# The list of rows for the first expert step made by itself, and one expert load held until those rows have landed

## The chip, the cores and the metric

The kernel runs on one core of a Trainium2 chip. The metric is the device time of one execution in microseconds (us), over several runs. A core has five engines that run side by side and wait for each other through semaphores: TensorE (PE in the profile; its weight loads are PEld), VectorE (DVE), ScalarE (ACT), GpSimd (POOL) and SyncE (SP). SP here issues loads; ACT issues stores; POOL issues the gathers of rows by index. Each of the three has a DMA queue of its own, and the 16 DMA engines serve them all.

## The reference

One step of a backbone of two layers over 640 tokens (128 of context, 512 latent), width 1024. Each layer mixes tokens (pooling beside latent attention), adds the result to x, normalises it to h2, and then runs a mixture of 16 experts on h2:

```
scores = sigmoid(t @ router_w)                    # 640 x 16
best   = the group of 4 experts with the highest sum of its two best
idx    = the two best experts inside that group; wts = their scores / their sum
act    = silu(t @ w_gate[e]) * (t @ w_up[e]) * gate[t, e]
out    = sum over e of act @ w_down[e]            # added to x, times a gate row
```

Every token goes to two experts, so there are 1280 pairs of token and expert per layer. An expert has 3 MB of weights (w_gate and w_up 1024 x 256, w_down 256 x 1024).

## The kernel before

**Steps.** The pairs of an expert are cut into chunks of 64 rows, and a step of the expert loop takes two chunks, 128 rows. Expert 0 always gets two chunks at least, so step 0 is expert 0 alone. How many steps there are follows from the counts (`n_more`, `fin`); layer 0 runs 14 here and layer 1 runs 15. Expert weights go through a ring of five buffers (`wring`); expert e stands in slot (e + 1) % 5. The first chunk's weights are read from the ring; the second chunk's are first copied by ACT and DVE (`half_weights`) into buffers of their own (`half_gu`, `half_d`), during the step before.

**How the lists come about.** At the end of attention's output projection the router's choice stands as a mask (`mask16`, 640 x 16). PE sums it (L1049 to L1055): for each token and expert its position among that expert's tokens (`pos`), and the totals (`tot`). DVE turns these into chunk counts and starts (L2123 to L2125), into a slot for each of the 1280 pairs (L2127 to L2132), and the slot into row and step (L2133 to L2136). Two comparisons against tables give one-hot matrices (`onep` over 128 rows, L2141, in two halves; `oneb` over steps, times the token number). PE multiplies them (ten products, L1060), which leaves in PSUM the token number for each row and step; DVE copies it into `idx` (L2145). Then DVE finds which chunk belongs to which expert, the last step of each expert (`fin`), the number of steps and the ring slots (L2147 to L2156), and the gates (L2184 to L2195).

**What waits for what.** POOL's `gather(0)` (L1611) waits for the stores of h2 to DRAM (`h_st`, issued by ACT at L1378) and for `idx`. PE fills the time with products that nobody reads (`stay_awake`, L678), reads the number of steps (L1066), waits for the rows (`moe_in`), transposes them (`turn_rows`, L1074); ACT (L1414) and DVE (L2165) copy the halves of the transposed rows out of PSUM. Then come the step's products: gate and up (L1104), activation on ACT (L1436) and DVE (L2232), its transposes (L1119) with those of the next step's rows between, and the down products (L1138). `gather(b)` for the next step waits until the former rows are transposed (`b_t`), and on POOL it stood behind the reading of the step count (`r_fin`).

**SP's order in this stage.** SP issues in the order of its program and stands at each wait: load_expert(0); load_expert(1) once the projection's buffers are free; the gate rows (L549); then, once the router's products are done (`r_pt`), load_expert(2); then it waits for x, the gates (`r_gate`), the slots (`r_slot`) and the landing of the first rows (`moe_in`), and issues experts 3 and 4; from expert 5 on each load waits until the last step of the expert five before it is done (`expert_done`).

**Names.** `link(...)` records a DVE operation and waits for its end before the next. `ts`, `tt`, `stt` and `red` are DVE operations with a scalar, with a tensor, with both, and a sum or maximum along a row. `value_load` reads a number from memory into a register of the engine. `L(s)` is what semaphore s counted in earlier layers.

Of the kernel before, what the change touches and what calls it, by code (L numbers as in the profile page):

```python
# [88 lines left out]
def constants():  # L89
# [42 lines left out]
    half("row", np.tile(i[None, :], (P, 1)))  # L132
# [12 lines left out]
def step_kernel(nc, x_prompt, x_sample, cache_ckv, cache_krope, c, c_ctx, ada_w, ada_b, norm1_g, norm2_g, w_in, pool_w,  # L145
# [3 lines left out]
    with es:  # L149
# [171 lines left out]
        is_ctx1 = big[:, 35760:35761]  # L321
        slot_p = big[:, rt + 2690:rt + 2695].bitcast(F16)
# [10 lines left out]
        lim = big[:, 37406:37408]  # L333
# [70 lines left out]
        def lsem(name, count):  # L404
# [8 lines left out]
        r_one, r_gate = lsem("r_one", 2), lsem("r_gate", 1)  # L413
# [19 lines left out]
        r_mask, r_tot, r_pe1, r_idx, r_slot, r_fin = (lsem(n, 1) for n in (  # L433
            "r_mask", "r_tot", "r_pe1", "r_idx", "r_slot", "r_fin"))
# [22 lines left out]
        def _(sp):  # L457
# [71 lines left out]
            for l in range(DEPTH):  # L529
# [72 lines left out]
                sp.wait_ge(r_pt, L(r_pt) + NT)  # L602
                load_expert(2)
# [3 lines left out]
                sp.wait_ge(moe_in[l], 16)  # L607
# [25 lines left out]
        def _(pe):  # L633
# [69 lines left out]
            for l in range(DEPTH):  # L703
# [351 lines left out]
                m.then_inc(r_tot, 1)  # L1055
                stay_awake(a7, 4)
                for j in range(2 * NT):
                    if j % NT == 0:
                        pe.wait_ge(r_one, L(r_one) + j // NT + 1)
                    m = mm(pair[1][:, 0:NSTEP], onep[:, j, :], oneb[:, j, :], start=(j == 0), stop=(j == 2 * NT - 1))  # L1060
                m.then_inc(r_pe1, 1)
                stay_awake(a7, 4)
                pe.wait_ge(r_slot, L(r_slot) + 1)
                pe.wait_ge(r_fin, L(r_fin) + 1)
                n_more = pe.value_load(n_more_s[0:1, 0:1], min_val=NSTEP_MIN - 1, max_val=NSTEP - 1)
# [25 lines left out]
                def step(n, last):  # L1091
# [24 lines left out]
                    gate_up(tb5, DE).then_inc(gu_mm, 1)  # L1116
                    def turn_act(k):
# [27 lines left out]
                step(0, False)  # L1145
# [11 lines left out]
        def _(act):  # L1157
# [19 lines left out]
            for l in range(DEPTH):  # L1177
# [293 lines left out]
                for part in range(2):  # L1471
                    f(pieces(half_gu)[:, :, part, :], pieces(wring[:, slot_of(0), 0:4096])[:, :, part, :], ACT.Copy)\
                        .then_inc(w_a, 1)
                act.wait_ge(y_fill, 16 * (NSTEP - NSTEP_MIN))
# [3 lines left out]
                rows_copy(1)  # L1478
# [7 lines left out]
        def _(pool):  # L1486
# [4 lines left out]
            for l in range(DEPTH):  # L1491
# [125 lines left out]
                gather(0)  # L1617
                pool.wait_ge(r_fin, L(r_fin) + 1)
                n_steps = pool.value_load(fin[0:1, NE - 1:NE], min_val=NSTEP_MIN, max_val=NSTEP)
                for b in range(1, NSTEP):  # L1620
# [44 lines left out]
        def _(ve):  # L1665
# [69 lines left out]
            for l in range(DEPTH):  # L1735
# [384 lines left out]
                select(3, 3, NT).then_inc(r_mask, 1)  # L2120
                ve.wait_ge(r_tot, L(r_tot) + 1)
                tot = pair[0][:, NT * NE:(NT + 1) * NE]
                link(tt(least, bc(tot, NTOK // CH), k_("least").rearrange("p (e k) -> p e k", k=NTOK // CH), ALU.is_gt))  # L2123
                link(red(nb, least, AX.X, ALU.add))
                link(v.tensor_tensor_scan(startx[:, 1:NE + 1], k_("ones")[:, 0:NE], nb, 0.0, ALU.mult, ALU.add))  # L2125
# [163 lines left out]
```

## Time and profile before

| | us |
|---|---|
| median of 3 runs (lowest, highest) | 1125.5 (1125.39, 1127.5) |
| the profiled execution | 1123.37 |
| its span, first to last instruction | 1121.6 |
| PE busy | 1067.8 (95%) |
| DVE busy | 570.0 (51%) |
| ACT busy | 388.7 (35%) |
| POOL busy | 205.3 (18%) |

The span is that of the profiled execution; what its time has beyond it is start and end. Busy shares are averages over stages with different limits, so they don't say where time can be had: the chain that ended last does. It follows the last instruction back to what released it, and so on to the start. The expert stage runs from 391.6 to some 562 us in layer 0 and from 917.7 to some 1091 us in layer 1.

### The profile page before, as it was taken

What the parts mean: (1) busy time and instruction counts of PE and PEld (TensorE: products, weight loads), DVE (VectorE), ACT (ScalarE), POOL (GpSimd) and SP (SyncE); (2) the same over time, 40 slices, a digit from 0 to 9 for tenths busy, and PEclk for the clock granted to TensorE, in tenths of its full rate; (3) what the DMA queues carried; (4) which work ended last, traced back from release to release, by engine and by line L of the source; (5) the groups of instructions that cost most, each with busy time, mean ns of one, the idle gap of its engine ahead of it and who ended that gap; (6) DMA issues with size and microseconds to landing.
All of it is one profiled execution on the core that took longest, in us unless ns stands there. A gap on an engine that the chain in (4) does not pass through costs nothing.

```text
span 1121.6 us, 17957 instructions
## 1 busy us (share of the span) xinstructions
PE 1067.8 (95%) x5920; PEld 591.2 (53%) x5921; DVE 570.0 (51%) x1219; ACT 388.7 (35%) x800; POOL 205.3 (18%) x313
## 2 busy tenths in 40 slices
PE   4999999999999899999999999899999989999997
PEld 1666564555544365555446665555644445555552
DVE  0344554665336744444574545476723664544557
ACT  0323233444211244444333222454511124444540
POOL 0133465000000100100062435800000011001003
PEclk9999999999999999999999999999999999999999
DMA  9940016658801899969981000558530399999917
GB/s 350 358 135 1 1 41 228 224 210 315 291 38 50 306 378 379 379 228 359 362 275 55 1 0 1 189 192 285 211 131 38 125 318 378 382 358 351 332 75 282
DMA packets 129064, 241.47 MB, mean 215 GB/s; under 512 B 12304, under 2 KB 92192, under 8 KB 122864
## 3 DMA queue, kind: packets, MB, share of 16 engines
q1 hardware_dynamic: 115904, 194.83, 49.6%
q0 software_dynamic: 7056, 25.69, 6.3%
q10 hardware_dynamic: 6048, 20.22, 4.5%
q8 instruction: 32, 0.52, 0.2%
q14 instruction: 24, 0.20, 0.1%
HBM read 213.63 MB, written 27.10 MB: 215 GB/s over the span
## 4 chain that ended last, share of the span: by engine, by line
PE 81%; DMA 8%; issue 3%; DVE 3%; SPq 2%; POOL 2%; ACT 1%; DVEq 1%; POOLq 0%; ACTq 0%
PE bank L1104 16%; PE pair L1030 12%; PE pair L751 8%; PE pair L1138 7%; PE pair L766 6%; DMA big<-ada_w 5%; PE pair L884 4%; PE pair L783 3%; PE bank L800 3%; PE bank L920 3%; PE bank L661 3%; PE pair L1074 2%; PE bank L899 2%; PE bank L735 2%; DMA big<-w_down 1%
## 5 line engine op out<-in xcount | busy, mean ns | idle before, releaser
L1104 PE MATMUL bank<-big,actT 128*64 (+1 forms) x928 | 206.3, 380 | 4.2 <-ACT actT L1414 1.9
L1104 PE MATMUL bank<-actT 128*64 128x256 f32 x928 | 206.5, 381 | 0.0
L1104 PEld LDWEIGHTS bank<-big,actT 128*64 128x64 f32 x928 | 124.7, 137 | 84.9 <-issue 27.8
L1030 PE MATMUL pair<-big,actT 128*128 128x512 f32 x320 | 142.7, 598 | 0.0
L1104 PEld LDWEIGHTS bank<-actT 128*64 128x64 f32 x928 | 124.7, 137 | 0.0
L1138 PE MATMUL pair<-big 128*64 (+1 forms) x464 | 106.0, 598 | 0.7 <-ACT big L1439 0.7
L1030 PEld LDWEIGHTS pair<-big,actT 128*128 128x128 f32 x320 | 59.0, 190 | 67.8 <-issue 67.6
L751 PE MATMUL pair<-big,actT 128*128 128x384 f32 (+1 forms) x320 | 93.7, 447 | 0.2 <-ACT actT L1187 0.2
L1955 DVE TENSOR_REDUCE mx<-pair 128x1 f32<-128x640 f32 x64 | 52.7, 823 | 72.4 <-PE pair L885 72.3
L1611 POOL DMA_INDIRECT big<-h_rows,big x29 | 28.1, 971 | 308.6 <-PE pair L1074 283.4
L751 PEld LDWEIGHTS pair<-big,actT 128*128 128x128 f32 x320 | 59.5, 190 | 29.1 <-ACT actT L1187 1.7
L661 PE MATMUL bank<-big,condT 128*32 128x512 f32 x384 | 55.4, 660 | 17.4 <-DMA big<-ada_w 17.3
L884 PE MATMUL pair<-big 96*128 96x512 f32 x128 | 70.7, 634 | 1.1 <-PE bank L661 0.9
L766 PE MATMUL pair<-actT,big 128*128 128x512 f32 (+1 forms) x256 | 70.9, 434 | 0.0
L2232 DVE TENSOR_TENSOR big<-big,bank 128x128 f32<-128x128 f32 x58 | 14.1, 284 | 111.1 <-PE bank L1104 111.1
L1427 ACT ACTIVATE actT<-big 128x1024 f32 x54 | 54.1, 1049 | 39.2 <-issue 17.9
L1600 POOL TENSOR_SCALAR ss<-big 128x1 f32<-128x1 f32 x10 | 3.0, 302 | 347.1 <-ACT big L1372 347.1
L1138 PEld LDWEIGHTS pair<-big 128*64 128x64 f32 x464 | 30.8, 136 | 55.3 <-issue 55.3
L2178 DVE COPY actT<-big 128x1024 f32 x54 | 35.0, 691 | 47.4 <-issue 23.7
L1436 ACT ACT_TABLE_LOAD x27 | 34.6, 1283 | 67.8 <-DVE big L2253 67.8
L1314 ACT ACTIVATE big<-pair,nmax 128x640 f32<-128x640 f32 x64 | 50.9, 795 | 18.9 <-DVE nmax L1958 18.5
L766 PEld LDWEIGHTS pair<-actT,big 128*128 128x128 f32 x256 | 39.1, 191 | 29.7 <-issue 29.7
(270 smaller groups left out, 1634.9 us busy)
## 6 DMA issues: line engine op xcount, KB each, us to landing
big<-ada_w SPq DMA_DIRECT2D x48, 1024.0 KB, 5.0
big<-w_gate SPq DMA_DIRECT2D x32, 1024.0 KB, 5.3
big<-w_up SPq DMA_DIRECT2D x32, 1024.0 KB, 9.0
big<-w_down SPq DMA_DIRECT2D x32, 1024.0 KB, 11.5
y_rows<-big ACTq DMA_DIRECT2D x28, 512.0 KB
big<-w_out SPq DMA_DIRECT2D x4, 2048.0 KB, 13.5
big<-mod_rows SPq DMA_DIRECT2D x16, 512.0 KB, 9.8
h_rows<-big ACTq DMA_DIRECT2D x10, 512.0 KB, 2.6
```

The source lines that it names most:

```text
L661: m = mm(a7[32 * j:32 * j + 32, :], condT[:, k, :], w[:, j, :], start=(k == 0), stop=(k == DC - 1), tile_position=(0, 32 * j), skip_group_ ...
L751: m = mm(in_bank(t)[:, to:to + n], actT[:, k, t * P:(t + 1) * P], vw.win_q[:, k, lo:lo + n], start=(k == 0), stop=(k == DC - 1))
L766: m = mm(pair[0][:, to:to + cols], vw.win_p[:, k, g * P:(g + 1) * P], actT[:, k, t0:t0 + cols], start=(k == 0), stop=(k == DC - 1))
L884: mm(dst[:, 0:HALF], q, vw.kT[0:QH, h, 0:HALF], start=True, stop=True)
L1030: m = mm(dst, actT[:, k, t * P:(t + 1) * P], vw.wo[n][:, k, :], start=(k == 0), stop=(k == DC - 1))
L1104: m = mm(dst[CH * h:CH * h + CH, 0:DE], xgT[:, k, CH * h:CH * h + CH], weights(h, k * 2 * DE + lo, DE), start=(k == 0), stop=(k == DC - 1) ...
L1138: m = mm(pair[1][CH * h:CH * h + CH, j * HALF:(j + 1) * HALF], acT[:, k, CH * h:CH * h + CH], weights(h, 4096 + k * D + j * HALF, HALF), s ...
L1314: f(prob[un % 4][:, :, :], score_bank(un)[:, 0:NLK * P].rearrange("p (k n) -> p k n", n=P), ACT.Exp, bias=nmax[:, un % 2:un % 2 + 1], scal ...
L1427: return f(pieces(half_gu), pieces(slot[:, 0:4096]), ACT.Copy)
L1436: f(sil, tb4[:, 0:DE], ACT.Silu).then_inc(b_sil, 1)
L1955: link(v.tensor_reduce(mx[:, un % 2:un % 2 + 1], score_bank(un)[:, 0:NLK * P], AX.X, ALU.max))
L2178: return v.tensor_copy(pieces(half_gu), pieces(slot[:, 0:4096]))
```

## The change

- DVE makes step 0's list from expert 0's column of the counts alone (`slot_0`), before the starts of the chunks are known. PE multiplies the one-hot rows with the token numbers (five products of one column, into another part of `pair[1]`), DVE copies that column into `idx`, and POOL gathers. The other steps' lists follow as before; `gather(1)` waits for them.
- The table `row` counts from 1 (a product with the mask is 0 where a token isn't expert 0's), and what is compared with it is shifted by one: `slot_p`, and `rel` in the tables of the last step, which need one limit instead of two.
- PE: one filler product before the first list, four between the lists, two behind; the four that stood behind the lists go. The waits for `r_slot` and `r_fin` and the reading of the step count move from before step 0 to behind its gate and up products (`products`, `rest`).
- DVE: the copy of step 0's transposed rows moves ahead of the limits and slots (L2149 to L2156) and the gates. ACT: its copy moves ahead of the waits for `r_fin` and `r_slot`. POOL: `gather(1)` moves ahead of the reading of the step count.
- SP: the wait for the landing of the first rows moves from behind `r_slot` to ahead of load_expert(2).

```diff
@@ -129,7 +129,7 @@
...
     half("ones16", np.ones((P, P)))
-    half("row", np.tile(i[None, :], (P, 1)))
+    half("row", np.tile(i[None, :] + 1, (P, 1)))
     half("step", np.tile(np.arange(NSTEP)[None], (P, 1)))
...
@@ -319,6 +319,7 @@
...
         is_ctx1 = big[:, 35760:35761]
+        slot_0 = big[:, rt + 2710:rt + 2713].bitcast(F16)[:, 0:NT]
         slot_p = big[:, rt + 2690:rt + 2695].bitcast(F16)
...
@@ -330,7 +331,7 @@
...
         slot_e = big[:, 37396:37396 + 2 * NT].bitcast(U32)
-        lim = big[:, 37406:37408]
+        lim = big[:, 37406:37407]
         hot_e = [part_s[:, t * P:(t + 1) * P] if t < 4 else big[:, 37248:37376] for t in range(NT)]
...
@@ -410,7 +411,8 @@
...
         xt_mm, xt_a, xt_d = lsem("xt_mm", 2 * NT), lsem("xt_a", NT + 1), lsem("xt_d", NT)
-        r_one, r_gate = lsem("r_one", 2), lsem("r_gate", 1)
+        r_one, r_gate = lsem("r_one", 3), lsem("r_gate", 1)
+        r_pe1, r_idx = lsem("r_pe1", 2), lsem("r_idx", 2)
         r_pt, r_ps, r_mm, r_l, r_e = (lsem(n, c) for n, c in (
...
@@ -430,8 +432,8 @@
...
         op_mm, op_g, op_x = (lsem(n, 2 * NT) for n in ("op_mm", "op_g", "op_x"))
-        r_mask, r_tot, r_pe1, r_idx, r_slot, r_fin = (lsem(n, 1) for n in (
-            "r_mask", "r_tot", "r_pe1", "r_idx", "r_slot", "r_fin"))
+        r_mask, r_tot, r_slot, r_fin = (lsem(n, 1) for n in (
+            "r_mask", "r_tot", "r_slot", "r_fin"))
         c_x = lsem("c_x", NT)
...
@@ -600,11 +602,11 @@
...
                 sp.wait_ge(r_pt, L(r_pt) + NT)
+                sp.wait_ge(moe_in[l], 16)
                 load_expert(2)
...
                 sp.wait_ge(r_slot, L(r_slot) + 1)
-                sp.wait_ge(moe_in[l], 16)
                 load_expert(3)
...
@@ -1053,16 +1055,17 @@
...
                 m.then_inc(r_tot, 1)
+                stay_awake(a7, 1)
+                pe.wait_ge(r_one, L(r_one) + 1)
+                for t in range(NT):
+                    m = mm(pair[1][:, HALF:HALF + 1], onep[:, t, :], k16("token")[:, t:t + 1], start=(t == 0), stop=(t == NT - 1))
+                m.then_inc(r_pe1, 1)
                 stay_awake(a7, 4)
...
                     if j % NT == 0:
-                        pe.wait_ge(r_one, L(r_one) + j // NT + 1)
+                        pe.wait_ge(r_one, L(r_one) + j // NT + 2)
                     m = mm(pair[1][:, 0:NSTEP], onep[:, j, :], oneb[:, j, :], start=(j == 0), stop=(j == 2 * NT - 1))
                 m.then_inc(r_pe1, 1)
-                stay_awake(a7, 4)
-                pe.wait_ge(r_slot, L(r_slot) + 1)
-                pe.wait_ge(r_fin, L(r_fin) + 1)
-                n_more = pe.value_load(n_more_s[0:1, 0:1], min_val=NSTEP_MIN - 1, max_val=NSTEP - 1)
                 stay_awake(a7, 2)
...
@@ -1088,7 +1091,7 @@
...
 
-                def step(n, last):
+                def products(n):
 
...
@@ -1114,6 +1117,12 @@
...
                     gate_up(tb5, DE).then_inc(gu_mm, 1)
+                    return weights
+
+                def rest(n, last, weights):
+
+                    w_a, w_d = w_s
+
                     def turn_act(k):
...
@@ -1142,7 +1151,16 @@
...
                 turn_rows(range(DC)).then_inc(b_t, 1)
-                step(0, False)
+                weights = products(0)
+                pe.wait_ge(r_slot, L(r_slot) + 1)
+                pe.wait_ge(r_fin, L(r_fin) + 1)
+                n_more = pe.value_load(n_more_s[0:1, 0:1], min_val=NSTEP_MIN - 1, max_val=NSTEP - 1)
+                rest(0, False, weights)
+
+                def step(n, last):
+
+                    rest(n, last, products(n))
+
                 with pe.Fori(1, n_more) as i:
...
@@ -1471,11 +1489,11 @@
...
                         .then_inc(w_a, 1)
+                rows_copy(1)
                 act.wait_ge(y_fill, 16 * (NSTEP - NSTEP_MIN))
...
                 n_more = act.value_load(n_more_s[0:1, 0:1], min_val=NSTEP_MIN - 1, max_val=NSTEP - 1)
-                rows_copy(1)
                 act.wait_ge(r_gate, L(r_gate) + 1)
...
@@ -1615,9 +1633,11 @@
...
                 gather(0)
+                pool.wait_ge(r_idx, L(r_idx) + 2)
+                gather(1)
                 pool.wait_ge(r_fin, L(r_fin) + 1)
                 n_steps = pool.value_load(fin[0:1, NE - 1:NE], min_val=NSTEP_MIN, max_val=NSTEP)
-                for b in range(1, NSTEP):
+                for b in range(2, NSTEP):
                     if b < NSTEP_MIN:
...
@@ -2118,12 +2138,18 @@
...
                 select(3, 3, NT).then_inc(r_mask, 1)
+                b_t, b_ta, b_td, b_sil, b_act, b_at, b_atc, b_sel, b_yd, gu_mm, dn_mm, b_st, *w_s = by_layer[l]
                 ve.wait_ge(r_tot, L(r_tot) + 1)
+                pos = pair[0][:, 0:NT * NE].rearrange("p (t e) -> p t e", e=NE)
+                link(tt(slot_0, pos[:, :, 0], mask16[:, :, 0], ALU.mult))
+                tt(onep[:, 0:NT, :], k16("row").unsqueeze(1).broadcast_to([P, NT, P]), bc(slot_0, P), ALU.is_equal)\
+                    .then_inc(r_one, 1)
                 tot = pair[0][:, NT * NE:(NT + 1) * NE]
...
                 link(red(nb, least, AX.X, ALU.add))
+                ve.wait_ge(r_pe1, L(r_pe1) + 1)
+                v.tensor_copy(idx[:, 0:1], pair[1][:, HALF:HALF + 1]).then_inc(r_idx, 1)
                 link(v.tensor_tensor_scan(startx[:, 1:NE + 1], k_("ones")[:, 0:NE], nb, 0.0, ALU.mult, ALU.add))
-                pos = pair[0][:, 0:NT * NE].rearrange("p (t e) -> p t e", e=NE)
                 link(stt(slot1, startx[:, 0:NE].unsqueeze(1).broadcast_to([P, NT, NE]), float(CH), pos, ALU.mult, ALU.add))
...
@@ -2132,7 +2158,7 @@
...
                 link(ts(slot_b[:, :], slot_i[:, :], 7, None, ALU.logical_shift_right))
-                v.tensor_copy(slot_p, slot_a[:, :])
+                ts(slot_p, slot_a[:, :], 1.0, None, ALU.add)
                 link(v.tensor_copy(slot_q, slot_b[:, :]))
...
@@ -2141,11 +2167,19 @@
...
                 ends = startx[:, 1:NE + 1]
-                ve.wait_ge(r_pe1, L(r_pe1) + 1)
-                v.tensor_copy(idx, pair[1][:, 0:NSTEP]).then_inc(r_idx, 1)
+                ve.wait_ge(r_pe1, L(r_pe1) + 2)
+                v.tensor_copy(idx[:, 1:NSTEP], pair[1][:, 1:NSTEP]).then_inc(r_idx, 1)
                 ts(is_ctx, pair[1][:, 0:NSTEP], float(SEQ), None, ALU.is_lt)
...
                 link(red(ecnt, ecmp, AX.X, ALU.add))
+                def rows_copy(n):
+
+                    ve.wait_ge(b_t, n)
+                    v.tensor_copy(xgT[:, 4:8, :], pair[0][:, HALF:2 * HALF].rearrange("p (k n) -> p k n", n=P)).then_inc(b_td, 1)
+
+                ve.sem_inc(b_yd, 1)
+                ve.sem_inc(w_s[1], 2)
+                rows_copy(1)
                 ts(fin, ends, 1.0, None, ALU.add)
...
@@ -2156,13 +2190,6 @@
...
                 ve.wait_ge(r_fin, L(r_fin) + 1)
-
-                b_t, b_ta, b_td, b_sil, b_act, b_at, b_atc, b_sel, b_yd, gu_mm, dn_mm, b_st, *w_s = by_layer[l]
-
-                def rows_copy(n):
-
-                    ve.wait_ge(b_t, n)
-                    v.tensor_copy(xgT[:, 4:8, :], pair[0][:, HALF:2 * HALF].rearrange("p (k n) -> p k n", n=P)).then_inc(b_td, 1)
 
...
@@ -2196,9 +2223,6 @@
...
                 ve.sem_inc(r_gate, 1)
-                ve.sem_inc(b_yd, 1)
-                ve.sem_inc(w_d, 2)
-                rows_copy(1)
                 ve.wait_ge(ld_w[slot_of(0)], loads_of(slot_of(0), 0) + loads_before(slot_of(0), l))
...
@@ -2207,11 +2231,10 @@
...
 
-                    ts(lim[:, 0:1], fin[:, NE - 1:NE], -1.0, float(P), ALU.add, ALU.mult)
-                    link(ts(lim[:, 1:2], fin[:, NE - 1:NE], float(P), -float(P + 1), ALU.mult, ALU.add))
-                    ts(slot_e, slot_i[:, :], lim[:, 1:2], None, ALU.min)
-                    link(ts(rel, slot_i[:, :], lim[:, 0:1], None, ALU.subtract))
-                    stt(gates_e, rel, 0.0, gates2[:, :], ALU.is_lt, ALU.mult).then_inc(e_idx, 1)
+                    link(ts(lim, fin[:, NE - 1:NE], float(P), -float(P + 1), ALU.mult, ALU.add))
+                    ts(slot_e, slot_i[:, :], lim, None, ALU.min)
+                    link(ts(rel, slot_i[:, :], lim, None, ALU.subtract))
+                    stt(gates_e, rel, 1.0, gates2[:, :], ALU.is_lt, ALU.mult).then_inc(e_idx, 1)
                     for w, dst in enumerate((hot_e, hot_b)):
...
```

## Rows read from the trace of the kernel before

**Rows 1.** The page: span, what the DMA engines moved in 40 slices, the chain by engine.

```profile
span 1121.6 us, 17957 instructions
...
GB/s 350 358 135 1 1 41 228 224 210 315 291 38 50 306 378 379 379 228 359 362 275 55 1 0 1 189 192 285 211 131 38 125 318 378 382 358 351 332 75 282
...
PE 81%; DMA 8%; issue 3%; DVE 3%; SPq 2%; POOL 2%; ACT 1%; DVEq 1%; POOLq 0%; ACTq 0%
```

**Rows 2.** The chain in order of time, layer 0: start us, us, what.

```profile
378.61 0.20 DVE big L2125
...
382.31 0.74 DVE big L2141
...
383.43 0.19 DVE big L2145
...
384.53 5.02 DMA big<-h_rows,big
...
389.59 1.11 PE pair L1074 x8
...
391.62 7.13 PE bank L1104 x64
...
403.69 7.04 PE bank L1104 x64
```

**Rows 3.** The same chain, layer 1.

```profile
917.74 7.13 PE bank L1104 x64
```

**Rows 4.** The timeline of DVE, both layers: start us, us, line, operation, tiles, idle before.

```profile
377.90 0.33 DVE L2123 TENSOR_TENSOR big<-pair,cst 128x160 f32<-128x160 f32 x1 [0.43 <-PE pair L1052]
...
384.39 0.75 DVE L2148 TENSOR_REDUCE big<-big 128x36 f32<-128x576 f32 x1
...
386.28 0.18 DVE L2156 TENSOR_SCALAR big<-big 128x36 int32<-128x36 int32 x1
...
388.41 0.38 DVE L2195 TENSOR_REDUCE gates<-big 128x5 f32<-128x80 f32 x2
...
904.62 0.33 DVE L2123 TENSOR_TENSOR big<-pair,cst 128x160 f32<-128x160 f32 x1 [0.43 <-PE pair L1052]
```

**Rows 5.** The timeline of PE, layer 0, the filler products.

```profile
383.24 3.68 PE L678 MATMUL bank<-cst 128*128 128x512 f32 x8
...
387.36 1.97 PE L678 MATMUL bank<-cst 128*128 128x512 f32 x4 [0.44 <-issue]
```

**Rows 6.** The instructions of line L1611 (the gathers), both layers: issue to landing.

```profile
DMA to landing us min/median/max: 4.1/7.0/8.0
```

**Rows 7.** The last h2 store of layer 0: ACT's timeline, and issue to landing.

```profile
373.42 0.33 ACTq L1378 DMA_DIRECT2D h_rows<-big  x1
...
DMA to landing us min/median/max: 8.4/8.4/8.4
```

**Rows 8.** The timeline of SP (expert loads), and issue to landing of w_down (L588).

```profile
371.85 0.38 SPq L586 DMA_DIRECT2D big<-w_gate  x1
...
389.63 0.37 SPq L586 DMA_DIRECT2D big<-w_gate  x1
...
390.67 1.30 SPq L588 DMA_DIRECT2D big<-w_down  x1
...
512.63 0.37 SPq L586 DMA_DIRECT2D big<-w_gate  x1
...
DMA to landing us min/median/max: 11.0/11.5/14.7
```

**Rows 9.** The timeline of ACT, layer 0.

```profile
391.22 1.05 ACT L1480 ACTIVATE big<-big 128x1024 f32<-128x1024 f32 x1
...
392.28 1.28 ACT L1436 ACT_TABLE_LOAD   x1
...
402.16 2.01 ACT L1427 ACTIVATE actT<-big 128x1024 f32 x2 [1.42 <-DMA big<-w_down]
```

**Rows 10.** Busy us by stretch: PE, PEld, DVE, ACT, POOL, granted clock, DMA share, GB/s.

```profile
1114.00:1121.00 7.00, 3.35 (x4) 0.97 (x4) 3.03 (x4) 0.00 (x0) 0.00 (x0) 0.76 0.56 223
```

## The prediction

> **What bounds the kernel now.** I read three views. The page first: TensorE is busy nearly all the time and carries 81% of the chain that ended last, with 8% on DMA, so only a place where TensorE stands and waits on that chain is worth anything [rows 1]. Then the chain in order of time, around the change. There the reader sees, in each layer, the expert loop begin late for one reason: VectorE makes the token lists of all steps, TensorE adds them up, VectorE copies them out at 383.43, the gather of the first rows goes out at 384.53 and lands 5.02 us later, and only then come eight transposes (389.59) and the first expert products (391.62). From there on, steps follow each other at 12.07 us without a hole [rows 2]. Third, the timelines of the engines between 377 and 403 us, to see who is free when the first list comes earlier. In layer 1 the same code runs 526.72 us later (904.62 less 377.90) [rows 4], but the products of step 0 begin at 917.74, 0.60 us earlier than that shift would give [rows 3], so there is less to gain there.
>
> **The change, part by part.** All times here are those of layer 0; the sum is made against the profiled execution, 1123.37 us with a span of 1121.6 [rows 1], which lies 2.1 us under the median of the runs, 1125.5.
>
> *First list.* The counts are there at 377.90 [rows 4]. New on VectorE: one 128x5 product (about 0.20, as the small scan) and one 128x640 comparison. Before, from such a comparison at 382.31 to the copy of its result at 383.43 were 1.12 us, TensorE's five small products in it [rows 2]. So the result stands at 378.10 + 1.12 = 379.22. But VectorE first does the two operations that used to follow the counts, 0.71 us (377.90 to 378.61) [rows 2, 4], beginning when the comparison ends after 0.74: the copy starts at 378.10 + 0.74 + 0.71 = 379.55, in place of 383.43. From copy to issue were 1.10 us [rows 2], so the gather goes out at 380.65. Gathers took 4.1 to 8.0 us to land [rows 6]; the first took 5.02 [rows 2], with expert 2's load issued before it, and that load is now held. I take 4.5: rows at 385.2.
>
> *The other lists* begin 1.04 us later than before: 0.09 behind the copy, at 379.64 in place of 378.61. They took 4.82 us to the copy (378.61 to 383.43) [rows 2], so they end at 384.46. TensorE's five plus five small products lie ahead of that. Then come two filler products instead of four. Four took 3.68 us from 383.24, 0.19 before the copy [rows 5], so two end at 384.27 + 1.84 = 386.1. This is 0.9 later than the rows: TensorE, not the gather, now sets the start, and 0.9 us of delay in the gather costs nothing. The other four fillers and the wait for the step count, which stood here, are gone.
>
> *To the first products.* From the first transpose to the first product were 2.03 us [rows 2], VectorE's and ScalarE's copies of the transposed rows in it. VectorE must be free for its copy at 387.2; its two long operations behind the lists ended 1.71 us after the copy's start (385.14) [rows 2, 4], so now at 386.2, and it is. First products at 386.1 + 2.03 = 388.1: 3.5 us earlier. In layer 1 388.1 + 526.72 = 914.85 against 917.74 [rows 3, 4]: 2.9. Sum 6.4 us.
>
> *What step 0 now waits for.* The limits of the steps and the gates move behind VectorE's copy of the rows, so that they end 1.3 us after 387.9, the end of that copy, and 2.3 us later, at 391.5 (before, from 385.14 to 386.46 and to 388.79) [rows 4]. Queued behind the gates are SP's loads of experts 3 and 4, and on ScalarE a copy of expert 0's down weights (1.05 us), a table load (1.28) [rows 9] and then the activation, which could thus start at 393.8. VectorE multiplies its result only once the products end, at 388.1 + 7.13 = 395.2 [rows 2]. So the products hide it, with 1.4 us between; without that cover it would cost what it is late, microsecond for microsecond. The second gather has its own list ready at 384.6 and goes out after the transposes, as it did; it took its time beside expert loads before too [rows 6], and keeps its distance to the transposes of step 0.
>
> *TensorE reads the step count* between the first products and the rest of step 0. On an idle engine that read and its wait took 0.9 us (386.46 to 387.36) [rows 4, 5]; between steps, where two such reads stand, no hole is seen (403.69) [rows 2]. So 0 to 0.9; I take 0.3, nearer the loop, as products are queued ahead of it here too: 0.6 for both layers.
>
> *Expert 2's load* goes from 371.85 to the landing of the rows, 385.3, ahead of SP's other waits. Its last part is issued 1.04 later (as 390.67 after 389.63) and lands 11.0 to 14.7 us after that (median 11.5) [rows 8]: 397.4 to 401.1. The reference's router, run on its inputs, gives layer 0 chunks of 64 tokens per expert of 2, 1, 1, 2, 3, 3, ...: step 1 holds experts 1 and 2, so expert 2's weights are copied during step 0, at 402.16 less 3.5 = 398.7 [rows 9], with about 0.4 us to spare. At the median nothing is lost, at 14.7 about 2.0; I take 0.2. In layer 1 experts 0 to 7 have two chunks each, expert 2 is first wanted in step 2, and nothing is lost.
>
> *The rest* (a constant table that counts from 1, one limit instead of two, the last tables one operation shorter) is worth 0 to 0.1 us per layer, hidden by the products of the last step.
>
> Sum: 6.4 less 0.6 less 0.2 = 5.6 us: 1117.8 for the profiled execution, 1119.9 for the median.
>
> **A rule weighed.** The gather also needs the last h2 rows stored. That store was issued at 373.42 and landed 8.4 us later, at 381.8 [rows 7], with expert 2's load issued just ahead of it; that load is now out of its way, and only the tail of the spread gate rows is left. By the Trainium skill (DMA: Bandwidth & Descriptors, Queues, rings and completion order) every DMA engine goes round-robin between the queues that have work, so a store on ScalarE's queue is stretched by SP's queue and not put behind it. By that rule the store comes out well before 380.65 and the sum stands; by the row alone it could still hold the gather, which is the second case below.
>
> **The rivals.** (1) *The store holds the gather.* If it still lands at 381.8 [rows 7], the gather goes out at about 382.7, lands at 387.2, and the products start at 389.3: 2.3 us saved, about 2.1 in layer 1. With the same costs 3.6 saved, 1121.9. For it: the 8.4 us. Against it: what stretched it is moved.
>
> (2) *Expert 2 is late.* Its load now competes with the second gather, and its copies stand before step 1's products without slack. At 14.7 us landing step 1 loses 2.0 in layer 0, and if the copies wait on into the next step some more: 2.5 to 3 saved, 1122.7. Against it: on a queue just empty the median is 11.5 [rows 8].
>
> (3) *Layer 0's end is set by its last loads.* If these don't move with TensorE, layer 0's 3.5 us come back and only layer 1's stay: 1122.9. Against it: expert 13's load goes out at 512.63 [rows 8], which is 391.62 plus ten steps of 12.1; by the counts that is when expert 8 leaves its buffer, so it moves with TensorE.
>
> (4) *The slower side: the weight stream sets the steps.* Moved behind the rows, expert 2's 3.1 MB cost 8.5 us at about 370 GB/s (378 to 379 in the slices behind the start) [rows 1]. Expert 3 then begins at 385.3 + 8.5 = 393.8 and not at 389.63 [rows 8], 4.2 us later, and I take as much for layer 1. If every later step waits for its weights, both delays reach the end: 8.4 us slower, 1133.9. It decides if expert 3 or 4 lands after its copies: one and two steps after 402.16 before [rows 9], so at 414.2 and 426.3, 3.5 earlier now, against landings that I put at 406 and 417 (8.5 us for each expert and 2.8 for a step's gather and store). That leaves over 4 us, and layer 0's rate falls to 228 GB/s later [rows 1], so the stream catches up.
>
> (5) *The clock.* The four fillers that go kept TensorE busy. The trace shows the granted clock below full only where TensorE was busy 3.35 of 7 us (0.76, between its levels of 1.2 and 2.4 GHz) [rows 10]; in the new order it is busy some 6.4 of the 7.6 us before the transposes. If the clock did fall to 1.2 GHz, the first products could take 7.1 us more in each layer, 8 us slower in all. The Trainium skill (TensorE: Matmul & The Clock Gate, Part 1) says that an engine not kept busy is put to half its clock; the trace agrees for that one stretch.
>
> **How the numbers follow.** Forecast 0.64, own range 1118 to 1122; store 0.12; expert 2 late 0.09; end of layer 0 0.07; stream 0.06; clock 0.02. The range from 1117.4 to 1124.0 takes in the first four with their unknown costs (all covers holding gives 6.4, and 1 us of scatter the low end) and leaves out the last two and some tails. A measurement of this kernel tells 0.2%, 2.25 us, from no change. Below 1123.25 lie nearly all of the first two cases and most of the next two: 0.82. Within 0.2% lie the rest of those, 0.10. Slower takes cases 4 and 5: 0.08.
>
> **What would show it.** Right: the first gather some 3.9 us earlier against the counts, landing before TensorE's fillers end; products of step 0 at about 388 and 915; steps still at 12.1; the y rows of layer 0's last step 3 us earlier or more. Wrong: the first gather issued right after the store lands (1); a hole before step 1's products that ends with w_down (2); layer 0 ending where it did (3); holes before steps 2 and 3 (4); a granted clock under 1.0 from 378 to 400 (5). A gap of 0.9 between first products and transposes of step 0 would mean that reading the count is not hidden.

## The result, and the profile after

Timed side by side with the kernel before (eight runs each), the changed kernel took 1121.49 us (1117.68 to 1124.25) against 1125.55 (1122.95 to 1131.87). The ratio is 0.9949, with a 95% interval of 0.9929 to 0.997: 5.7 us of 1125.5 saved, between 3.4 and 8.0. That ratio goes with the means of the runs; the medians lie only 4.1 us apart. Forecast were 5.6 us and 1119.9.

The profiled execution of the changed kernel is, by chance, the longest of its eight, 1124.25 us with a span of 1122.4, so its span must not be set beside that of before (1121.6 [rows 1]). What differs is ahead of the change: VectorE's first operation behind the counts of layer 0 stands at 381.98 and stood at 377.90, though up to there only the held load differs. In the ten traces of this study that instant lies anywhere from 377.90 to 381.98. So all positions below are taken from VectorE's first operation behind the counts of their own layer, or compared after 4.08 us (layer 0) and 3.66 us (layer 1) have been taken off.

The page of the changed kernel, as [rows 1]. DMA's share of the chain that ended last has grown from 8 to 11%, partly by a new wait that comes below:

```profile
span 1122.4 us, 17961 instructions
...
PE 76%; DMA 11%; DVE 4%; SPq 3%; issue 3%; POOL 1%; ACT 1%; DVEq 0%; POOLq 0%; ACTq 0%
```

VectorE's timeline of the changed kernel, layer 0, the columns of [rows 4]. The new product follows the counts, the first list is copied at 383.63, the others at 388.59:

```profile
381.98 0.17 DVE L2144 TENSOR_TENSOR big<-pair,mask 128x5 f16<-128x5 f32 x1 [0.43 <-PE pair L1054]
...
383.63 0.16 DVE L2151 CAST big<-pair 128x1 uint32<-128x1 f32 x1
...
388.59 0.18 DVE L2171 CAST big<-pair 128x17 uint32<-128x17 f32 x1 [0.38 <-PE pair L1067]
```

TensorE's timeline, as [rows 5], with the places where it waited: the two fillers, step 0's first products in both layers, and in each layer the transposes of step 1, which waited for the second gather.

```profile
388.40 1.96 PE L680 MATMUL bank<-cst 128*128 128x512 f32 x4
...
392.18 0.40 PE L1107 MATMUL bank<-big,actT 128*64 128x256 f32 x1 [0.94 <-ACT actT L1432]
...
400.15 0.55 PE L1077 MATMUL pair<-cst,big 128*128 128x128 f32 x3 [0.84 <-DMA big<-h_rows,big]
...
918.54 0.40 PE L1107 MATMUL bank<-big,actT 128*64 128x256 f32 x1 [0.94 <-ACT actT L1432]
...
926.71 0.55 PE L1077 MATMUL pair<-cst,big 128*128 128x128 f32 x3 [1.04 <-DMA big<-h_rows,big]
```

With the shifts taken off, the first products stand at 388.10 in layer 0 and 914.88 in layer 1; the prediction said 388.1 and 914.85. The new thing is the wait of 0.84 and 1.04 us one step later.

The chain of waits around it, layer 0, in order of time (start us, us, what). The first gather isn't on the chain any more; the second is. L1628 is POOL's wait for the transposes, here an instruction of its own ahead of the gather:

```profile
390.37 0.89 PE pair L1077 x8
391.25 0.02 issue
391.28 0.02 POOLq L1628
391.30 0.71 issue
392.00 8.10 DMA big<-h_rows,big
```

POOL's timeline of the changed kernel (the idle time before each gather in brackets), and below it the same stretch of the kernel before. Before, the second gather went out 0.26 us after step 0's last transpose (390.70, the 1.11 us from 389.59 in [rows 2]); now 0.74 us after it (391.26):

```profile
384.71 1.21 POOL L1629 DMA_INDIRECT big<-h_rows,big  x1 [8.78 <-DVE big L2151]
392.00 0.95 POOL L1629 DMA_INDIRECT big<-h_rows,big  x1 [6.08 <-PE pair L1077]
401.74 0.94 POOL L1629 DMA_INDIRECT big<-h_rows,big  x1 [8.78 <-PE pair L1077]
```

```profile
390.96 1.18 POOL L1611 DMA_INDIRECT big<-h_rows,big  x1 [5.22 <-PE pair L1074]
```

From issue to landing in the changed kernel, layer 0, one answer per instruction. In this order: the last h2 store (5.8 us, was 8.4 [rows 7]), the first gather (4.4, was 5.02 [rows 2]), the second gather (8.1), expert 2's w_down (11.5). The last answer, by itself, is that of the second gather before.

```profile
DMA to landing us min/median/max: 5.8/5.8/5.8
...
DMA to landing us min/median/max: 4.4/4.4/4.4
...
DMA to landing us min/median/max: 8.1/8.1/8.1
...
DMA to landing us min/median/max: 11.5/11.5/11.5
```

```profile
DMA to landing us min/median/max: 7.6/7.6/7.6
```

SP's timeline: expert 2's load starts when the first rows have landed, expert 3's 6.4 us later.

```profile
389.20 0.38 SPq L588 DMA_DIRECT2D big<-w_gate  x1
...
390.25 1.98 SPq L590 DMA_DIRECT2D big<-w_down  x1
395.60 0.37 SPq L588 DMA_DIRECT2D big<-w_gate  x1
...
513.89 0.37 SPq L588 DMA_DIRECT2D big<-w_gate  x1
```

Busy time by stretch (the columns of [rows 10]). While the load is held the DMA engines stand nearly still; from 392 on they are full, and that is when the second gather is under way. The granted clock is 1.00 throughout, TensorE's full level of 2.4 GHz.

```profile
382.00:384.00 2.00, 1.84 (x9) 0.68 (x9) 1.86 (x7) 0.00 (x0) 0.00 (x0) 1.00 0.04 14
...
392.00:394.00 2.00, 1.82 (x18) 1.50 (x20) 1.73 (x12) 0.00 (x0) 0.95 (x1) 1.00 1.09 383
```

### The profile page after: what moved, and what is told of

Same layout as the page of the kernel before. It is cut to its first block, busy times and chain, and to the rows that moved or that the text cites. A ratio compares the mean times of both kernels' runs of the same rounds, so it can differ in the third digit from the quotient of the medians.

```text
span 1122.4 us, 17961 instructions
## 1 busy us (share of the span) xinstructions
PE 1062.4 (95%) x5918; PEld 590.9 (53%) x5919; DVE 572.4 (51%) x1223; ACT 388.5 (35%) x800; POOL 205.3 (18%) x313
## 4 chain that ended last, share of the span: by engine, by line
PE 76%; DMA 11%; DVE 4%; SPq 3%; issue 3%; POOL 1%; ACT 1%; DVEq 0%; POOLq 0%; ACTq 0%
PE bank L1107 13%; PE pair L1032 12%; PE pair L753 8%; PE pair L1147 6%; PE pair L768 6%; DMA big<-ada_w 5%; PE pair L886 4%; PE pair L785 3%; PE bank L802 3%; PE bank L922 3%; PE bank L663 3%; PE bank L901 2%; PE pair L1077 2%; PE bank L737 2%; DMA big<-w_down 1%
```

## The experiments

The theory was: the list by itself and the held load belong together (the first makes the gather early, the second makes it and the store ahead of it fast), TensorE's fillers then set the start, and what is missing is taken by the second gather, which now runs beside the held load (e3 bears out only a part of this last point). Rivals were that one half does it all, that the wait at step 1 is the reading of the step count, and that the hold costs the weight stream something.

This table was read from the timelines of all the traces. "Start" is the first product of step 0, "step" the distance from there to the first product of step 1, both as layer 0 / layer 1; "loops" is the sum over both layers from VectorE's first operation behind the counts to the last down product of the expert loop. Positions are us from that first operation.

| kernel | start | step | loops | median of runs | ratio to before, 95% |
|---|---|---|---|---|---|
| before | 13.72 / 13.12 | 11.99 / 11.98 | 379.55 | | 1 |
| the changed kernel | 10.20 / 10.26 | 12.72 / 12.89 | 374.70 | 1121.49 | 0.9949 (0.9929 to 0.997) |
| e1, the same again | 10.22 / 10.25 | 12.79 / 13.02 | 380.14 | 1120.95 | 0.9945 (0.9924 to 0.9966) |
| e2, list without hold | 12.87 / 12.94 | 13.61 / 13.50 | 381.30 | 1129.34 | 1.0029 (1.0016 to 1.0042) |
| e3, hold without list | 13.23 / 13.13 | 11.96 / 11.91 | 378.69 | 1125.57 | 1.0002 (0.9985 to 1.0019) |
| e4, two row buffers | 10.46 / 10.27 | 11.92 / 11.90 | 372.98 | 1118.55 | 0.9932 (0.9912 to 0.9951) |
| f1, one filler | 9.47 / 9.54 | 12.65 / 13.43 | 373.39 | 1119.40 | 0.9937 (0.992 to 0.9954) |
| f2, e4 and f1 | 9.46 / 9.52 | 11.93 / 11.91 | 370.99 | 1117.38 | 0.9924 (0.9902 to 0.9947) |
| f3, longer hold | 10.20 / 10.26 | 18.31 / 11.91 | 384.49 | 1131.54 | 1.0048 (1.0027 to 1.0069) |
| f4, e2 with fillers | 13.60 / 13.93 | 11.93 / 11.90 | 379.93 | 1126.93 | 0.9998 (0.9981 to 1.0014) |

The kernel before had a median of 1126.16 us beside e1 to e4 (23 runs) and of 1126.82 beside f1 to f4 (22 runs). The sum over the loops, from one execution each, agrees with the ratios to some 1.5 us: it is 4.85 us shorter than before in the changed kernel, 6.57 in e4, 8.56 in f2, and 4.94 longer in f3, where the ratios give 5.7 (6.2 by e1), 7.7, 8.6 shorter and 5.4 longer; the widest gap is e2's, 1.75 us longer against 3.3. It fails for e1, whose profiled execution (1128.43 us, the longest of its seven) has two steps of 15.8 and 14.9 us late in layer 0, with the granted clock at 0.50 in the second, that no other trace of the changed kernel shows; of e1 only the start and the first step are used.

**e1: the changed kernel, nothing altered**

```diff
(no edit)
```

> The changed kernel once more, unaltered, for a second profile of it. In the first profile, counted from VectorE's first operation behind the expert counts, the first products of step 0 begin after 10.20 us in layer 0 and 10.26 in layer 1 (before: 13.72 and 13.12), step 1 begins after 22.92 and 23.15 (before: 25.71 and 25.10), and the last step ends 2.87 and 1.98 us earlier than before. Theory: these come from the order of the waits, so they recur within 0.2 us, the wait of TensorE for the second gather (0.84 and 1.04) too, and the ratio is 0.995 to 0.996. Rival: the smaller gain of step 1 is an accident of one execution; then it comes out at 3.5 and 2.9 this time.

Measured: 1120.95 us, ratio 0.9945. The start and the wait at step 1 recur to 0.13 us, so both belong to the kernel and not to one execution.

**e2: the list by itself, expert 2's load not held**

```diff
                 sp.wait_ge(r_pt, L(r_pt) + NT)
-                sp.wait_ge(moe_in[l], 16)
                 load_expert(2)
...
                 sp.wait_ge(r_slot, L(r_slot) + 1)
+                sp.wait_ge(moe_in[l], 16)
                 load_expert(3)
```

> The early list without the hold: expert 2's load goes out where it did before. Theory: the list's copy comes 5.5 us after the counts became 1.65 as in the changed kernel, but the h2 store lands 8.4 us after its issue again, some 3.9 us after the counts, so the gather is issued about 4.8 us after the counts and not 2.7, and beside expert 2's load it takes 5 to 7.6 us to land: first products of step 0 after 11.9 to 14.4 us in layer 0 against 10.2 with the hold and 13.7 before. Time within 0.2% of before or up to 3 us faster. Rival: the hold does nothing, since the load is through when it matters; then 10.2 stays and the time is that of the changed kernel or better, as expert 2 lands early and the second gather has less beside it.

Measured: 1129.34 us, 0.16 to 0.42% slower than before. The list alone gives back more than it brings. The chain of e2, layer 0, in order of time:

```profile
373.92 8.21 DMA h_rows<-big
...
382.42 6.75 DMA big<-h_rows,big
...
391.25 8.81 PE bank L1107 x64
```

The store takes 8.21 us, as it did before (8.4 [rows 7]), and the gather, whose list is ready, waits for it; then the gather itself takes 6.75 us beside expert 2's load, instead of 4.4. That was the first rival of the prediction, and here it is. It had put the products at 389.3, 11.4 us behind the counts; they come at 12.87, since the gather too is longer than its 4.5 us. And it has a second price, which the prediction had named for another case: TensorE stands idle for 2.54 us, and then step 0's products take 8.81 us instead of 7.13. First TensorE's timeline of e2, step 0's transposes with the idle time before them; then the busy time by stretch (the granted clock is the figure behind the five engines):

```profile
389.22 1.09 PE L1077 MATMUL pair<-cst,big 128*128 128x128 f32 x8 [2.54 <-DMA big<-h_rows,big]
```

```profile
389.00:390.00 1.00, 0.78 (x7) 0.79 (x8) 0.00 (x0) 0.00 (x0) 0.00 (x0) 1.00 0.00 0
...
391.00:392.00 1.00, 0.75 (x4) 0.55 (x6) 0.90 (x8) 0.00 (x0) 0.93 (x1) 0.69 0.00 0
392.00:393.00 1.00, 1.00 (x8) 0.73 (x6) 0.86 (x5) 0.00 (x0) 0.03 (x1) 0.50 0.51 49
```

Half speed is TensorE's lower level, 1.2 GHz. It is the same in layer 1 (step 13.50).

**e3: the kernel before, expert 2's load held**

```diff
                 sp.wait_ge(r_pt, L(r_pt) + NT)
+                sp.wait_ge(moe_in[l], 16)
                 load_expert(2)
...
                 sp.wait_ge(r_slot, L(r_slot) + 1)
-                sp.wait_ge(moe_in[l], 16)
                 load_expert(3)
```

> The kernel before with the hold alone: expert 2's load waits for the first rows, everything else is as before. Theory: the gather lands in 4.4 instead of 5.0 us, and the fillers of TensorE let 0.3 us of it through in layer 0 and nothing in layer 1; step 1 then loses about as much as in the changed kernel by the second gather, 0.3 to 1. Time 1125 to 1126.5, no change that can be measured. Rival: the hold is a price in itself, since expert 2, 3 and 4 come 4 us later against their use: holes before steps 1 to 3, 2 to 4 us per layer, 1128 or more.

Measured: 1125.57 us, ratio 1.0002. The hold has no price and no gain of its own. Its first gather lands 4.3 us after an issue at 388.0, so at 392.3, but in the old order TensorE reads the step count and runs its fillers until 392.8, and that now sets the start. The chain of e3, layer 0:

```profile
390.82 1.98 PE bank L678 x4
392.79 0.89 PE pair L1074 x8
```

The loss at step 1 that the theory gave this run, 0.3 to 1 us, didn't come: the steps are 11.96 and 11.91 us long. The second gather runs beside the held load here too, and takes the 7.6 us that it took before (7.8 in layer 1). POOL's timeline, and issue to landing:

```profile
393.94 1.17 POOL L1611 DMA_INDIRECT big<-h_rows,big  x1 [4.74 <-PE pair L1074]
```

```profile
DMA to landing us min/median/max: 7.6/7.6/7.6
```

It goes out 0.26 us after the transposes (393.68) and lands 0.25 us before step 0's products end (401.49 against 401.74). So the held load beside it isn't enough to make TensorE wait.

**e4: the second gather into a buffer of its own**

```diff
+        xg1 = at(0, D)
...
+                sp.wait_ge(b_t, 2)
                 load_expert(4)
...
-                    if b > 0:
+                    if b > 1:
...
-                        xg, None, h2_rows, bass.IndirectOffsetOnAxis(ap=idx[:, b:b + 1], axis=0)).then_inc(g_in, 16)
+                        xg1 if b == 1 else xg, None, h2_rows, bass.IndirectOffsetOnAxis(ap=idx[:, b:b + 1], axis=0)).then_inc(moe_in1[l] if b == 1 else g_in, 16)
...
+                    src = xg1 if isinstance(n, int) else xg
```

The second gather lands in `xg1` with a count of its own, and TensorE's transposes of step 1 read from there, so it need not wait for step 0's transposes. The buffer is expert 4's slot in the ring, so that expert's load waits for the transposes of step 1. The reading of the step count stays where the change put it.

> The changed kernel with a buffer of its own for the second gather, so that it goes out when its list is ready and doesn't wait until the first rows are transposed; expert 4's load, whose slot it borrows, waits for the transposes of step 1. Theory: what step 1 loses against step 0 is the late second gather. It now goes out some 2 us earlier and lands before the products of step 0 end, so step 1 begins 12.0 us after step 0 and not 12.7 and 12.9: after 22.2 us in both layers, 0.7 and 0.9 us gained, 1.6 us in all. What is then left over 11.98 (the distance of the first two steps before) is the price of reading the step count, between 0 and 0.9. Rival: the second gather was not what step 1 waited for, or the reading of the step count behind it costs as much: the distance stays at 12.7 or more.

Measured: 1118.55 us. The second gather goes out at 385.5, still takes 8.1 us and lands well before step 1; the step is 11.92 and 11.90 us, shorter than before by 0.07. So the whole excess over 11.99 in the changed kernel comes from the gather's late landing, and the reading of the step count, which still stands there, costs nothing.

**f1: one filler product fewer in front of step 0**

```diff
-                stay_awake(a7, 2)
+                stay_awake(a7, 1)
```

> The changed kernel with one filler product behind the lists in place of two. Theory: the fillers, not the gather, set the start of step 0. The gather lands 7.1 us after the counts, the fillers ended at 8.2; one less, 0.92 us, lets the transposes begin at 7.3 and the first products at 9.3 in place of 10.2 in both layers; step 1 follows at 22.0 to 22.2, since the second gather goes out 0.9 earlier too: 1.8 us less than the changed kernel in all. Rival: the granted clock, already at half for 2.5 us in one execution here, falls without the filler, and the first products take up to 1.7 us longer, as they did in the kernel with the list alone; then step 1 begins at 23 or later.

Measured: 1119.40 us. The start comes 0.73 and 0.72 us earlier, so TensorE's fillers do set it, and the granted clock stays at 1.00 through both layers, against the rival. Of the 1.8 us expected 1.3 came: the loop ends 0.9 us earlier in layer 0 and 0.4 in layer 1, where the second gather lands only 0.2 us earlier. The chain of f1 in layer 1, where this gather took 8.98 us and TensorE waited 1.6:

```profile
912.16 0.70 issue
912.86 8.98 DMA big<-h_rows,big
```

**f2: e4 and f1 together**

```diff
(the edits of e4 and f1)
```

> A buffer of its own for the second gather and one filler. Theory: both gains add up, first products at 9.3 and step 1 at 21.2 us after the counts in both layers, 3.4 us less than the changed kernel and 1.8 less than two buffers alone. In layer 0 the copies of expert 2's weights are then due 19.8 us after the counts, and its load lands at 19.5 to 20.2, so up to 0.5 of it may be lost there. Rival: as with one filler alone, the clock falls; or expert 2 is late by more, and step 1 of layer 0 (which needs it) is later than step 1 of layer 1 (which doesn't) by over 0.5.

Measured: 1117.38 us, ratio 0.9924 with an interval of 0.9902 to 0.9947, the fastest here; the intervals of e4, f1, f2 and the changed kernel overlap, so it is the traces, one each, that rank them. Neither rival came: the clock stayed at 1.00, and both layers begin step 1 alike, 21.4 us behind the counts. The chain of f2, layer 0, has neither gather on it:

```profile
385.38 0.96 PE bank L684 x2
...
388.27 7.13 PE bank L1111 x64
395.40 0.48 PE pair L1081 x3
```

**f3: expert 2's load held until the second rows have landed too**

```diff
-                sp.wait_ge(moe_in[l], 16)
+                sp.wait_ge(moe_in[l], 32)
                 load_expert(2)
```

> The changed kernel with expert 2's load held until the second rows have landed too. Theory: the second gather then has the DMA engines to itself, lands in 4.4 in place of 8.1 us, and TensorE doesn't wait for it; but the load starts some 7 us later, lands 27 us after the counts, and layer 0, whose step 1 copies expert 2, begins step 1 at 28 to 28.5 in place of 22.9. Layer 1 first copies it for step 2, and begins step 1 at 22.2, 0.9 earlier than now. In all 4 to 5 us slower than the changed kernel, about 1125. Rival: the load has more slack than that, and both layers begin step 1 at 22.2 (1119); or the whole stream of weights is late, and layer 1 loses as much as layer 0 (1131).

Measured: 1131.54 us, 0.27 to 0.69% slower than before. The chain of f3, layer 0:

```profile
388.64 0.71 issue
389.35 4.27 DMA big<-h_rows,big
...
394.75 11.64 DMA big<-w_down
...
406.63 1.07 ACT actT L1445
...
407.84 9.81 PE bank L1107 x64
```

Two things are seen. Without the load beside it the second gather takes 4.27 us (4.4 in layer 1) where it took 8.1, and the wait at step 1 is gone in layer 1 (step 11.91): so its length comes from the load. And in layer 0 the 7.1 us by which expert 2's last part goes out later (15.42 us behind the counts instead of 8.27) turn into a hole of 6.2 us before step 1. The theory had put the kernel near the time before; it missed the clock, which fell to half speed at the end of the hole, before the first product (407.84), so that step 1's products take 9.81 us:

```profile
406.00:407.00 1.00, 0.00 (x0) 0.00 (x0) 0.30 (x1) 0.37 (x1) 0.00 (x0) 0.74 1.10 350
...
408.00:410.00 2.00, 2.00 (x10) 1.11 (x12) 1.97 (x4) 1.58 (x2) 0.00 (x0) 0.50 1.10 349
```

In layer 1, where expert 2 is wanted one step later, there is no hole at step 1, but the weight stream stays late, and one of the last steps is 15.2 us long (12.1 in the changed kernel). This is the prediction's second and fourth rival, produced on purpose.

**f4: e2 with TensorE kept busy**

```diff
(the edit of e2, and)
-                stay_awake(a7, 2)
+                stay_awake(a7, 6)
```

> The early list without the hold, with six filler products behind the lists in place of two, so that TensorE does not idle while the gather lands (it idled 2.54 us, and then ran 3 us at half its clock). Theory: of what that kernel lost, the clock is 1.7 us per layer: the first products begin at 12.9 again (the fillers end at 12.0, so at 14 at most), and step 1 follows 12.0 later in place of 13.6, so at 25 to 26; the time is that of the kernel before or 1 to 2 us under it. Rival: the clock had no part in it, and step 1 still follows after 13.5 us.

Measured: 1126.93 us, ratio 0.9998. With six fillers in place of two TensorE is busy while the late gather comes, and the products of step 0 are back at 7.13 us, the step at 11.93. (In layer 1 the clock was at 0.50 from 910 to 912, among the fillers; the products there ran at 1.00.) The chain of f4, layer 0, and the granted clock there, 1.00:

```profile
386.96 5.25 PE bank L680 x12
...
394.03 7.13 PE bank L1107 x64
```

```profile
394.00:396.00 2.00, 1.97 (x19) 1.61 (x21) 1.74 (x10) 0.00 (x0) 0.81 (x1) 1.00 0.35 43
```

So e2's loss against before was the clock: 1.6 and 1.5 us of step 0 (13.61 and 13.50 against 11.99 and 11.98). What the list brings without the hold is at most the 0.85 and 0.18 us by which e2 starts earlier, and f4's fillers use that up.

## Why the prediction was right

*The first list and the start.* Predicted: copy 379.55, issue 380.65, rows at 385.2, other lists 384.46, transposes at 386.1, products 388.1. Measured, less 4.08: 379.55, 380.63, 385.05, 384.51, 386.1 to 386.3, 388.10. Every step of that sum held, and f1 confirms its turning point, that TensorE's fillers and not the gather set the start. Layer 1 came out at 914.88 for 914.85. The 6.4 us forecast are 6.38 (3.52 and 2.86).

*That list and hold need each other.* The prediction took 4.5 us for the gather "with expert 2's load issued before it, and that load is now held", and kept the store as its first rival. e2 and e3 show that neither half does anything for the time alone, and e2 that this rival was only kept away by the hold: with it the store landed after 5.8 us (4.1 in layer 1), without it after 8.2. In e2 the store went out 0.5 us behind the last part of expert 2's load (373.92 after 373.39) and landed at 382.13, 6.3 us before that part (388.41). So it was stretched, and not put behind. The rule weighed there, of the Trainium skill (DMA: Bandwidth & Descriptors, Queues, rings and completion order), is that every DMA engine goes round-robin between the queues that have work; the trace agrees.

*The second gather: the term that was mis-sized.* It "keeps its distance to the transposes of step 0", said the prediction, and priced it at 0. It measured 0.73 us in layer 0 and 0.91 in layer 1 (steps of 12.72 and 12.89 against 11.99 and 11.98), 1.64 together. Before, this gather had had next to no room: 390.96 + 7.56 = 398.52 against the end of step 0's products at 398.75 [rows 2], 0.2 us, and as much in layer 1. Its issue then came 0.48 us later behind the transposes (0.74 for 0.26), and its landing took 0.5 longer in layer 0 and 0.75 in layer 1 (8.1 and 8.3 for 7.56). So what failed is the distance that it was to keep, and the room, which the prediction didn't work out: it looked for what the moved load would do to expert 2's own date and to the stream. That the gather's length comes from the load is shown by f3 (4.27 without it), that its lateness is all of the excess by e4; and e3 shows that the held load beside it, with the old order on POOL, costs nothing.

*Why it went out later.* The change puts POOL's wait for the other lists right ahead of its wait for the transposes, and the trace then has a wait instruction of its own (POOLq L1628) before the gather, which starts 0.70 or 0.71 us behind it. So it is in both layers of all six kernels with that order (the changed one, e1, e2, f1, f3, f4), in f3 with the DMA engines idle. Every gather of the ten traces that waits for the transposes without such an instruction starts 0.26 to 0.28 us behind them; in e4 and f2 the second gather waits for its list alone, and starts 0.27 us behind that. No run changed this by itself, so the cause is read from the traces and not tried. Why the landing took 0.5 to 0.75 us longer than before and in e3 stays open.

*Reading the step count* was priced at 0.3 us per layer, 0.6 together; e4 has it at 0. *Expert 2* was priced at 0.2; its w_down landed at 401.8, which is 397.7 less the shift, the early end of the range given (397.4 to 401.1), no step was late by it, and f3 shows the room: 7.1 us later gave a date of the copy 5.8 us later (406.63 behind 379.33 against 403.51 behind 381.98), so 1.4 us; but some 0.7 of this is step 1's own lateness.

The three errors have both signs: 0.6 and 0.2 us not spent, 1.64 lost. The loops are 4.85 us shorter, where 5.6 were forecast, and the runs can't tell these apart. So the forecast of the time was right, and the sum behind it in its main term and mechanism; the smaller terms cancelled in part. That 5.7 came out so near to 5.6 is luck: the interval is 4.6 us wide, and the medians, the ratio and the loops give 4.1, 5.7 and 4.85.

*The other rivals.* Expert 13's load goes out at 513.89, 2.8 us earlier after the shift than the 512.63 of [rows 8], so layer 0's end moved with TensorE (2.87 us), against the third. The stream was not late, against the fourth, and the hold by itself has no price (e3). The clock stayed at 1.00, against the fifth; in e2 it did fall, at the place that was named and by a smaller price than the 8 us (1.6 and 1.5 us of step 0), since it came back within the first products.

## What to carry to other kernels

When a load or a wait is moved, look at every transfer near its new place and at the room that each of them had, not only at the date of the load itself: a distance that is said to be kept has to be worked out. A wait that is put right ahead of another one may delay what stands behind both; on POOL the traces show 0.48 us of it. Two edits that need each other can each be worth nothing alone, so a test of one half says little of the whole. Where the room of a transfer is 0.2 us, a buffer of its own is the safer answer; here e4 and f2 bring the step back to 11.9 us.

## What the runs showed of the hardware

- A 512 KB gather that took 4.3 to 4.6 us with the load queue still (first gathers of the changed kernel and e3, both of f3) took 6.75 (e2's first) to 8.98 (f1's second) beside expert loads; the last 512 KB store took 4.1 to 5.8 us with expert 2's load held, and 7.9 to 8.4 beside it.
- The granted clock fell to 0.50 after TensorE had been idle for 2.54 us (e2) and for 6.2 (f3), and not at the same point: at 391 to 392 in e2, where it had worked again since 389.22; at 406 to 407 in f3, where it stood until 407.84.
- Such a hole isn't seen ahead of every fall. In e4's trace the clock is at 0.50 among the fillers of layer 0, behind a stretch (376 to 378) with TensorE busy 0.60 of 2 us, where the changed kernel was busy 0.59 of 2 us (380 to 382) and kept 1.00. Busy time by stretch in e4:

```profile
376.00:377.00 1.00, 0.40 (x1) 0.00 (x0) 0.86 (x6) 1.00 (x2) 0.00 (x0) 1.00 0.70 283
377.00:378.00 1.00, 0.20 (x7) 0.20 (x7) 0.64 (x4) 0.93 (x1) 0.00 (x0) 1.00 0.12 49
...
380.00:381.00 1.00, 1.00 (x2) 0.34 (x1) 0.90 (x5) 0.00 (x0) 0.09 (x1) 0.50 0.07 16
```

  The start came 0.26 us later than in the changed kernel there, since the four fillers between the lists (5.38 us instead of 3.68) took up the time in which TensorE otherwise waited for VectorE's lists (0.48 and 0.61 us). What the two stretches differ in, no run showed.
- POOL started a gather 0.26 to 0.28 us behind the transposes that released it. Where a wait instruction of its own stood between the two, the gather started 0.70 or 0.71 us behind that (twelve gathers in six kernels).
